# Score products of two mixing stages over 64 partitions in turns, masks ahead of low splits, and the last squares summed by TensorE

## The diff under test

In `stick` and `swa` each score product contracts over the 64 rows of its own head, at a tile position of that head's rows; the zeros, their GpSimd memsets and the semaphores of these are gone, and q is written once for both heads. The products of even and odd heads come in turns. In `swa` one PSUM bank (the first token tile's scores) is written by both; the odd heads' products into it wait for the even ones (`sw_even`), and the even and odd heads' other scores are put into separate banks. VectorE's `late`, with the masks, comes ahead of the low splits in `swa`. At the end of the kernel, ScalarE squares the last pair of features before it scales them, the last GpSimd addition is left out and TensorE adds that pair's squares into the same PSUM columns. At the start, the first low split comes ahead of the first low part of x.

```diff
@@ -567,7 +567,7 @@
 
 
     region = ExitStack()
-    sk_q = sb("sk_q", [P, 2, 2, 2 * T], F32, region)
+    sk_q = sb("sk_q", [P, 2, 2 * T], F32, region)
     sk_k = sb("sk_k", [P, 2, 2 * T], F32, region)
     sk_v = sb("sk_v", [P, 2, T // P, 4 * HD], F32, region)
     sk_e = sb("sk_e", [P, 6 * T], F32, region)
@@ -580,7 +580,6 @@
     sk_const = sem("sk_const")
     sk_z, sk_abs, sk_ex, sk_ln, sk_spd, sk_sum, sk_wr = [sem(n) for n in ("sk_z", "sk_abs", "sk_ex", "sk_ln", "sk_spd", "sk_sum", "sk_wr")]
     sk_pv, sk_ohi = [sem(n) for n in ("sk_pv", "sk_ohi")]
-    sk_zero = sem("sk_zero")
     SK_UNITS = HEADS // 4
     SK_QK = 2 * SK_UNITS
     SK_SLOTS = SK_QK + SK_UNITS
@@ -621,7 +620,7 @@
     region = ExitStack()
     sw_t = sb("sw_t", [P, 2, 2 * T], F32, region)
     sw_c = sb("sw_c", [P, 2, 2 * T], F32, region)
-    sw_q = sb("sw_q", [P, 2, 2, 2 * T], F32, region)
+    sw_q = sb("sw_q", [P, 2, 2 * T], F32, region)
     sw_s = sb("sw_s", [P, 2 * T], F32, region)
     sw_S = sb("sw_S", [P, 2, 6 * T], F32, region)
     sw_PT = sb("sw_PT", [P, 6 * T], F32, region)
@@ -631,15 +630,16 @@
     region.close()
     sw_rot, sw_cos, sw_sin, sw_qr, sw_scored, sw_masked, sw_neg, sw_dm, sw_exp, sw_snk = [
         sem(n) for n in ("sw_rot", "sw_cos", "sw_sin", "sw_qr", "sw_scored", "sw_masked", "sw_neg", "sw_dm", "sw_exp", "sw_snk")]
-    sw_dn, sw_rd, sw_sc0, sw_sc1, sw_turned, sw_PTd, sw_pv, sw_ohi, sw_zero = [
-        sem(n) for n in ("sw_dn", "sw_rd", "sw_sc0", "sw_sc1", "sw_turned", "sw_PTd", "sw_pv", "sw_ohi", "sw_zero")]
+    sw_dn, sw_rd, sw_sc0, sw_sc1, sw_turned, sw_PTd, sw_pv, sw_ohi, sw_even = [
+        sem(n) for n in ("sw_dn", "sw_rd", "sw_sc0", "sw_sc1", "sw_turned", "sw_PTd", "sw_pv", "sw_ohi", "sw_even")]
     SW_UNITS = HEADS // 4
     SW_TICKS = SW_UNITS + NPAIR
     SW_BANK, SW_OUT = 3, 7
 
     def sw_scores(a, tile):
 
-        return ps[:, SW_BANK + a // 2, T * (a % 2):T * (a % 2 + 1)] if tile else ps[:, SW_BANK + 2, P * a:P * (a + 1)]
+        c, odd = divmod(a, 2)
+        return ps[:, SW_BANK + odd, T * c:T * (c + 1)] if tile else ps[:, SW_BANK + 2, P * a:P * (a + 1)]
 
     def sw_biased(u, a, tile):
         S = sw_S[:, u % 2, :]
@@ -1077,12 +1077,12 @@
                     mask = sk_mask[:, :].unsqueeze(1).broadcast_to([P, 2, P])
                     pe.wait_ge(sk_const, 2)
                     for c in range(2):
-                        for odd in range(2):
-                            q, first = sk_q[:, u % 2, odd, T * c:T * (c + 1)], T * c
-                            nc.tensor.matmul(sk_first(sk_all, odd)[:, c, :], sk_k[:, u % 2, first:first + P], q,
-                                             start=c == 0, stop=False, skip_group_check=True)
-                            nc.tensor.matmul(sk_second(sk_all, odd)[:, c, :], sk_k[:, u % 2, first + P:first + T], q[:, P:T],
-                                             start=c == 0, stop=False, skip_group_check=True)
+                        for scores, at0 in ((sk_first, 0), (sk_second, P)):
+                            for odd in range(2):
+                                rows, first = slice(HD * odd, HD * (odd + 1)), T * c + at0
+                                nc.tensor.matmul(scores(sk_all, odd)[:, c, :], sk_k[rows, u % 2, first:first + P],
+                                                 sk_q[rows, u % 2, first:T * (c + 1)], start=c == 0, stop=False,
+                                                 tile_position=(rows.start, 0), skip_group_check=True)
                     for odd in range(2):
                         for out in (sk_first(sk_all, odd)[:, :, 0:P], sk_second(sk_all, odd)):
                             mm = nc.tensor.matmul(out, sk_ident[:, :], mask, start=False, stop=True, skip_group_check=True)
@@ -1179,11 +1179,16 @@
                         pe.wait_ge(sw_PTd, u - 1)
                     if u:
                         pe.wait_ge(sw_masked, 8 * u)
-                    for a in range(4):
-                        for tile, keys in ((1, T), (0, P)):
-                            first = T * (a // 2) + P * tile
-                            mm = nc.tensor.matmul(sw_scores(a, tile), sw_q[:, u % 2, a % 2, first:first + P], kdup[:, u, 0:keys],
-                                                  start=True, stop=True)
+                    for a, tile in ((0, 0), (1, 1), (2, 0), (3, 1), (0, 1), (1, 0), (2, 1), (3, 0)):
+                        c, odd = divmod(a, 2)
+                        rows, first = slice(HD * odd, HD * (odd + 1)), T * c + P * tile
+                        keys = T if tile else P
+                        if (a, tile) == (1, 0):
+                            pe.wait_ge(sw_even, u + 1)
+                        mm = nc.tensor.matmul(sw_scores(a, tile), sw_q[rows, u % 2, first:first + P], kdup[rows, u, 0:keys],
+                                              start=True, stop=True, tile_position=(rows.start, 0))
+                        if (a, tile) == (2, 0):
+                            mm.then_inc(sw_even, 1)
                     mm.then_inc(sw_scored, 1)
 
             pe.wait_ge(kv_dupd, 1)
@@ -1225,18 +1230,27 @@
             if layer == "swa":
                 swa()
 
-        for c in range(KC):
-            pe.wait_ge(final_y, c + 1)
+        def turned(chunks):
+            for c in chunks:
+                pe.wait_ge(final_y, c + 1)
+                for t in range(T // P):
+                    tr = nc.tensor.transpose(ps[:, OUT_TURNED[2 * t + c // 4], P * (c % 4):P * (c % 4 + 1)],
+                                             fin[:, c, P * t:P * (t + 1)], ident)
+            return tr
+
+        def summed(squared, first):
             for t in range(T // P):
-                tr = nc.tensor.transpose(ps[:, OUT_TURNED[2 * t + c // 4], P * (c % 4):P * (c % 4 + 1)],
-                                         fin[:, c, P * t:P * (t + 1)], ident)
-        tr.then_inc(final_turned, 1)
-        pe.wait_ge(acc_done, NPAIR * (LAST + 1))
-        for t in range(T // P):
-            for c in range(2):
-                mm = nc.tensor.matmul(ps[:, BANK_LAST, t:t + 1], acc[:, T * c + P * t:T * c + P * (t + 1)], ones[:, 0:1],
-                                      start=c == 0, stop=c == 1)
-        mm.then_inc(ss_ready, 1)
+                for c in range(2):
+                    mm = nc.tensor.matmul(ps[:, BANK_LAST, t:t + 1], squared[:, T * c + P * t:T * c + P * (t + 1)], ones[:, 0:1],
+                                          start=first and t == 0 and c == 0, stop=not first and c == 1, skip_group_check=True)
+            return mm
+
+        turned(range(KC - 2))
+        pe.wait_ge(acc_done, NPAIR * LAST + NPAIR - 1)
+        summed(acc, True)
+        pe.wait_ge(sq_done, (NPAIR - 1) * (LAST + 1))
+        summed(sq_last, False).then_inc(ss_ready, 1)
+        turned(range(KC - 2, KC)).then_inc(final_turned, 1)
 
 
     @block.scalar
@@ -1265,13 +1279,13 @@
                 for c in range(2 * m, 2 * m + 2):
                     nc.scalar.activation(operand[which][0][:, c, :], x[:, c, :], ACT.Copy,
                                          scale=gains[:, col + c:col + c + 1]).then_inc(xhi_done, 1)
-            for c in range(2 * m, 2 * m + 2) if e == LAST else ():
-                col = GAIN["final_norm_2"] + c
-                nc.scalar.activation(fin[:, c, :], x[:, c, :], ACT.Copy, scale=gains[:, col:col + 1]).then_inc(final_y, 1)
             act.wait_ge(acc_done, NPAIR * e)
             if m == 0 and e:
                 act.wait_ge(ss_ready, e)
             nc.scalar.activation(squares_of[m][:, :], xpair(m), ACT.Square).then_inc(sq_done if m else acc_done, 1)
+            for c in range(2 * m, 2 * m + 2) if e == LAST else ():
+                col = GAIN["final_norm_2"] + c
+                nc.scalar.activation(fin[:, c, :], x[:, c, :], ACT.Copy, scale=gains[:, col:col + 1]).then_inc(final_y, 1)
 
         def norm(e, cols=T):
 
@@ -1997,7 +2011,6 @@
 
             stage_norm("stick", lambda: split_low(*ahead_of(st, 0, 0), (0,)))
             norm_columns(2, e)
-            dve.wait_ge(sk_zero, 1)
             for t in range(SK_TICKS):
                 n = st["base"] + t
                 if t >= SK_SLOTS:
@@ -2010,11 +2023,7 @@
                     if u > 1:
                         dve.wait_ge(sk_z, u - 1)
                     if t % 2 == 0:
-                        for odd in range(2):
-                            rows = slice(HD * odd, HD * (odd + 1))
-                            op = nc.vector.scalar_tensor_tensor(pair(sk_q[rows, u % 2, odd, :]), pair(bank_of(st["fill"] + t)[rows, :]), HD ** -0.5,
-                                                                r_of(e)[rows, :, :], ALU.mult, ALU.mult)
-                        op.then_inc(evac_done, 1)
+                        scaled(sk_q[:, u % 2, :], st["fill"] + t, e, HD ** -0.5)
                     else:
                         scaled(sk_k[:, u % 2, :], st["fill"] + t, e)
                 else:
@@ -2060,10 +2069,7 @@
                     dve.wait_ge(sw_sin, u + 1)
```

(33 more changed lines are left out.)

## The computation

```python
# stick: strict = key < query
z = einsum('bqhd,bshd->bhqs', q, k) * HEAD_DIM ** -0.5
log_beta = log_sigmoid(z)
log_1m_beta = where(strict, log_beta - z, 0.0)
suffix = cumsum(log_1m_beta, axis=3, reverse=True) - log_1m_beta
out = einsum('bhqs,bshd->bqhd', where(strict, exp(log_beta + suffix), 0.0), v)

# swa: window of 128 keys, rotary q and k
s = einsum('bnqhgd,bnkhd->bnhgqk', qb, kb) * HEAD_DIM ** -0.5
s = where(valid, s, -inf)
p = softmax(concatenate([s, sink], -1), -1)[..., :-1]
out = einsum('bnhgqk,bnkhd->bnqhgd', p, vb)

# end
y = x * rsqrt(mean(x * x, -1) + eps) * final_norm
```

## Where the time went without the edit

| what | value |
|---|---|
| time, median of 3 | 2215.93 us |
| profiled execution, its own time | 2216.06 us |
| span of its trace | 2214.3 us |
| TensorE products (PE), busy | 2153.7 us, 97% |
| TensorE weight loads (PEld), busy | 1942.3 us, 88% |
| VectorE (DVE), busy | 1607.3 us, 73% |
| ScalarE (ACT), busy | 1301.6 us, 59% |
| GpSimd (POOL), busy | 578.5 us, 26% |
| chain that ended last, share of PE / DVE / ACT | 87% / 7% / 3% |
| mean granted TensorE clock | 0.993 of full speed |

### Profiler output for the unedited kernel

The page is one execution under the profiler, slowest core; times in us unless marked ns, Lnnn a source line. Parts: engine busy times, 40 slices in busy tenths (PEclk is TensorE's granted clock), DMA queues, the critical chain, the costliest instruction groups (busy, mean ns, idle before and its releaser), DMA issues.

```text
span 2214.3 us, 39607 instructions
## 1 busy us (share of the span) xinstructions
PE 2153.7 (97%) x14195; PEld 1942.3 (88%) x14195; DVE 1607.3 (73%) x1907; ACT 1301.6 (59%) x1801; POOL 578.5 (26%) x453
## 2 busy tenths in 40 slices
PE   8999888999999999999999999999999999999998
PEld 7889878888888899999888888999888888888887
DVE  7875767887787676666887687645886787586873
ACT  5654755665565565664665566454665566445663
POOL 3421542441342000000442243100341243122430
PEclk9999999999999999999999999999999999999999
DMA  6665456565556555544566566544566456533562
GB/s 213 191 207 165 141 167 218 187 203 185 180 190 208 168 164 164 156 150 145 170 191 215 160 191 212 162 130 134 183 197 208 159 190 205 165 105 124 189 216 97
DMA packets 371157, 387.92 MB, mean 175 GB/s; under 512 B 11334, under 2 KB 366031, under 8 KB 371056
## 3 DMA queue, kind: packets, MB, share of 16 engines
q1 hardware_dynamic: 357104, 369.14, 52.7%
q10 hardware_dynamic: 13952, 17.41, 2.5%
HBM read 376.02 MB, written 10.49 MB: 175 GB/s over the span
## 4 chain that ended last, share of the span: by engine, by line
PE 87%; DVE 7%; ACT 3%; issue 1%; POOL 0%; DMA 0%; ACTq 0%; POOLq 0%; DVEq 0%
PE ps L816 43%; PE ps L817 23%; PE ps L770 3%; PE ps L771 3%; PE ps L772 3%; DVE wlo L1669 2%; PE ps L791 1%; PE ps L793 1%; PE ps L792 1%; PE ps L860 1%; DVE xg L1687 1%; PE ps L862 1%; PE ps L861 1%; PE ps L1001 1%; ACT whi L1259 1%
## 5 line engine op out<-in xcount | busy, mean ns | idle before, releaser
L1669 DVE TENSOR_TENSOR wlo<-raw,whi 128x1024 fp32r<-128x1024 f32 (+2 forms) x652 | 884.7, 1368 | 159.9 <-ACT whi L1259 158.9
L816 PE MATMUL ps<-xg,whi 128*128 128x512 f32 x2816 | 981.9, 392 | 3.6 <-DVE wlo L1669 1.8
L1259 ACT ACTIVATE whi<-raw 128x1024 fp32r<-128x1024 f32 (+2 forms) x652 | 720.7, 1113 | 200.5 <-PE ps L817 131.1
L817 PE MATMUL ps<-xg,wlo 128*128 128x256 f32 x2816 | 794.6, 282 | 0.0
L816 PEld LDWEIGHTS ps<-xg,whi 128*128 128x128 f32 x2816 | 529.4, 188 | 117.5 <-DVE xg L1687 3.3
L817 PEld LDWEIGHTS ps<-xg,wlo 128*128 128x128 f32 x2816 | 533.1, 189 | 0.2
L816 PE MATMUL ps<-hT,whi 128*128 128x512 f32 x1408 | 488.5, 390 | 0.0
L817 PE MATMUL ps<-hT,wlo 128*128 128x256 f32 x1408 | 397.1, 282 | 0.0
L816 PEld LDWEIGHTS ps<-hT,whi 128*128 128x128 f32 x1408 | 264.3, 188 | 55.4
L817 PEld LDWEIGHTS ps<-hT,wlo 128*128 128x128 f32 x1408 | 266.1, 189 | 0.0
L2173 POOL TENSOR_TENSOR gate_r<-gate,r 128x512 f32<-128x512 f32 x88 | 189.6, 2154 | 287.4 <-DVE gate L1747 287.4
(11 more groups left out here) (270 smaller groups left out, 3033.0 us busy)
## 6 DMA issues: line engine op xcount, KB each, us to landing
raw<-in_ffn_w_in SPq DMA_DIRECT2D x352, 512.0 KB, 3.4
raw<-in_ffn_w_out SPq DMA_DIRECT2D x64, 768.0 KB, 4.8
raw<-in_ffn_w_out SPq DMA_DIRECT2D x64, 640.0 KB, 4.8
raw<-in_w_kv SPq DMA_DIRECT2D x48, 512.0 KB, 3.5
raw<-in_a_w_in SPq DMA_DIRECT2D x32, 512.0 KB, 4.3
raw<-in_b_w_q SPq DMA_DIRECT2D x24, 512.0 KB, 3.6
raw<-in_sb_w_qkv SPq DMA_DIRECT2D x24, 512.0 KB, 4.1
bias_by_distance<-bias_rows ACTq DMA_DIRECT2D x12, 768.0 KB, 6.2
```

The costliest lines, as they stand in the source:

```text
L816: nc.tensor.matmul(out, whi[:, par, w], both, start=first and k == 0, stop=False)
L817: mm = nc.tensor.matmul(out[:, 0:T], wlo[:, par, w], both[:, 0:T], start=False, stop=last and k == total - 1)
L1259: nc.scalar.activation(whi[:, par, off:off + size], raw[:, 2 * par + half, :size], ACT.Copy).then_inc(hi_done, 1)
L1669: nc.vector.tensor_tensor(wlo[:, par, off:off + size], raw[:, 2 * par + half, :size], whi[:, par, off:off + size].bitcast(F32), ALU.subtra ...
```

## A guess before measuring

TensorE was taken to set the pace, with an all-engine chain at the end; score products about 6.4 us less a few tenths, masks 3.4 and 1 us, end 2.2 us, start zero: about 12.5 us, giving 2203.4 us, range 2198 to 2209.

## Timing with the edit

The kernel now needs 0.81% less time.

The changed kernel takes 2199.49 us in the median (2199.38 to 2202.46), against 2218.14 us for the kernel before beside it: a ratio of 0.9919, with a 95% interval of 0.9908 to 0.9931. The four times of the kernel before run from 2215.85 to 2221.84 us, two near each end, so its median depends on which executions it is taken from.

A forecast was written before the change was run, and what follows sets the result against it.

The forecast's parts named there:

- Score products: Third and last mixing stages: sixteen instructions in turns take 1.73 us, 0.8 us less per unit; about 6.4 us over both.
- the few tenths: Last stage: a deduction from the 6.4 us of score products for the wait between even and odd heads.
- Not by half: Score products of even and odd heads in turns overlap, but less than half: 0.108 us per instruction, from the second stage.
- Masks: Last stage: TensorE's 3.59 us wait goes, counted as 3.4 us, plus 1 us for values reaching the output products sooner.
- without clock to win back: Last stage: the masks' new order was given no gain from TensorE's clock beyond the 3.4 us and 1 us.
- Score products in the last stage: Last stage taken to be like the third: four units at 0.8 us less each, within the 6.4 us for both.
- The way to the other side: Head pairs run one after another and low splits come 3.7 us late in two ticks, eating 3.4 and 2.2 us: 2218 us.
- The end: Before the final norm: the scaling of 0.91 us and GpSimd's 1.30 us leave the chain, 2.2 us.
- The start: Reordering at the kernel's start counted as zero, as the same VectorE work ends there.

## Afterwards

### Why the prediction had the direction right and the gain too small

The forecast was 2203.4 us, 12.5 us faster, in a range of 2198 to 2209; the changed kernel takes 2199.49 us, 1.5 us inside that range, and the traces differ by 16.7 us.

**The main cause.** Of the 16.7 us, 11.9 us are the last mixing stage, 3.6 us the third stage's score products and 2.2 us the end, less 1.2 us at the start. In the last stage, masks ahead of the low splits (VectorE's making of the weights' low parts) took away the wait of TensorE for the masks and the lower clock behind it, and only with that order could the faster score products count there. The stage fell from 70.50 to 58.59 us. With the masks' order alone it took 65.49 us, with the faster score products alone 70.73 us. So, with the low splits ahead of the masks, every microsecond that the score products saved in this stage turned into waiting and lower clock: the longest wait for the masks went from 3.59 to 5.25 us. With the masks ahead alone, VectorE waited for slow score products and was 1.16 us late with the next queries. For the whole kernel the medians, with intervals some 5 to 7 us wide, point the same way: the masks' order alone was worth 5.7 us, the score products alone 3.7 us (all of it in the third stage), both together, with the 2.2 us of the new end taken off, 14.7 us. The stage's 11.9 us are made up of about 4.5 us of score products, 3.8 us of waiting for the masks, 3.0 us of clock and 0.4 us of other waits taken together; 0.2 us is not assigned. One of the two clock dips, 1.5 us, may be chance in part: with the masks' order alone it was still there in the profiled execution, behind a wait of 1.74 us that the changed kernel has too.

**Score products: right in kind, undersized.** The prediction held that heads in turns overlap, but not by half, and that one unit of four heads would save 0.8 us, 6.4 us over both stages less a few tenths. That the turns make the gain is shown: ordered head by head, the same sixteen instructions took 2.48 us in the third stage instead of 1.51 us. But a unit saved 1.0 us, and the stages gained 3.6 and about 4.5 us from it, without the few tenths. "Not by half" is what failed. In the third stage of the changed kernel the two instructions of a pair, one of each head, start less than 0.01 us apart, and from a pair of 256 columns to the next it takes 0.22 us, as it takes for one such instruction in head-by-head order; eight pairs make 1.3 of the 1.51 us, and 0.2 us stands at the beginning and the end of the group. In the second stage's group, from which I had worked, the eight instructions in turns took 0.76 us and the four without a partner 0.74 us; I had priced these four at 0.63 us, by the time per column of a group over 128 rows, and so the turns too high. The Trainium skill's "TensorEngine Tiling (Array Packing)", under "Key Properties", says that different tiles can load weights and multiply in parallel; the pairs agree with that. 2.53 us falling to 1.51 us, a factor of 1.68, stays short of the factor of two that its "Theoretical Speedup" gives as the most.

**Masks: the wait was right, "without clock to win back" was wrong.** The prediction gave 3.4 us for the wait and 1 us for values that reach the output products sooner. The waits for the masks fell by 3.8 us and those for the values by 1.1 us, but 0.5 us of this came back as longer waits for ScalarE's probabilities (0.9 to 1.4 us), which the prediction, with TensorE idle only for VectorE there, did not have. It denied the clock any part. But behind the 3.59 us wait, the granted clock was 0.71 over 5.8 us, and the same products took 5.8 us that take 4.3 us in the changed kernel; behind the 2.65 us wait for the third unit's values it was 0.62, and 4.4 us shrank to 2.9 us. Both dips went, and with them 1.5 us each. The dip is in the trace of the kernel before: it was a price of the wait, and should have been added to it. This failed step is the largest part of the 4.2 us by which the forecast gain fell short of the traces; the undersized score products are some 2 us more, and the slower start, 1.2 us, goes the other way.

**Score products in the last stage, taken as certain.** The prediction added the last stage's score products to the masks' gain as if they were independent. They were not, as the two parts alone show; the sum held because both were made together.

**The way to the other side did not come.** The prediction feared that head pairs would run one after the other and that the low splits, behind the masks, would come late. In the last stage of the changed kernel the trace shows no wait of TensorE for a low split, and the pairs ran side by side.

**The end: right.** 2.2 us were forecast from the scaling's 0.91 us and GpSimd's 1.30 us; the step from the last residual to the norm fell from 4.01 to 1.80 us.

**The start: counted as zero, and unsettled.** In the profiled execution it is 1.2 us slower, for the granted clock was 0.58 from 17.2 to 21.0 us, behind an idle of 1.98 us. Another kernel with the same start had no such dip, and with the old start back the median is the same 2199.49 us. No cost of the order is shown.

### What to carry to other kernels

When one engine runs ahead of another only to wait for it, look first at the order of work on the other: what the waiting engine needs next goes ahead of what it needs a tick later. Speeding up the engine that waits brings nothing until then, as 70.73 us with faster score products alone against 70.50 us for the last stage show, and reordering alone brings only part (65.49 us, against 58.59 us with both). And price a wait of TensorE with what follows it: in the kernel before, two waits cost 3.59 and 2.65 us, and 1.5 us more each in products at a lower clock.

### What the runs showed of the hardware

- Two 64-row instructions of different heads can take no longer than one: in the third stage, from a pair of 256 columns to the next it took 0.22 us in turns, and from a single one to the next the same 0.22 us in head-by-head order.
- Low splits on VectorE and a product on GpSimd slow each other. Side by side, two halves of a low split took 3.43 us and GpSimd's rotary product 2.18 us; apart, 2.35 us and 1.27 us. Beside the masks, which read PSUM and one tile of SBUF, GpSimd's product took 1.29 us. The Trainium skill's "SBUF — State Buffer", under "Who interferes with whom", says that a VectorE instruction with two SBUF inputs contends with a GpSimd instruction that reads SBUF, and that one with a single SBUF input does not, outside VectorE's two-port modes; these times agree. By putting the masks there, the new order also took the low splits out of GpSimd's way.
- The same wait does not always bring the same clock. A wait of 1.74 us before the third output slot was followed by full clock in the changed kernel and by 0.69 with the masks' order changed alone.
- At the start, the same instructions ran at about half speed in one execution (a pair of products every 0.64 us) and at full speed in another (every 0.35 us). With the slow products ahead of the second low split, TensorE idled 0.43 us for it and the first stage's down products came at 137.9 us; with the slow ones behind it, TensorE had idled 1.98 us and they came at 139.1 us.
